# Experts of a grouped mixture in rounds of 32 rows over four column groups, with block transposes on VectorE

## What was changed

A round has 32 rows instead of 64. Gathers fetch quarter rows: partition 32g + s gets quarter g of row s, so that VectorE's transpose of 32 x 32 blocks brings features onto partitions and TensorE's transposes fall away, for the rows and for the hidden values. Both products go through four column groups of 32 with 256 output columns each. All further rounds of an expert come first, each complete (hidden and output product) before the next begins; then its main round. TensorE counts w1 and w3 used at the last hidden product and w2 at the last output product. VectorE multiplies each result by the gate as it leaves PSUM, so that the combination at the end of the layer is two operations per tile on VectorE and none on ScalarE. The routing tables have one column per round (64 in all) instead of eight per expert, and are built with bfloat16 one-hot matrices in two planes. Scatters write 128 quarter rows of 1 KB.

```diff
-SL = 64
+SL = 32
 RMAX = T // SL
+QW = 256
+NJ = 80
...
-        w2_v = A["moe_w2"].rearrange("l e (h p j) n -> (l e) p h (j n)", h=2, j=2)
+        w2_v = A["moe_w2"].rearrange("l e (p j) n -> (l e) p (j n)", j=4)
...
-                pool.dma_start(gB[:, :], src.partition_broadcast(P)).then_inc(s_gB, 16)
+                if ffn:
+                    for g in range(4):
+                        pool.dma_start(gC[32 * g:32 * g + 32, :], src[QW * g:QW * (g + 1)].partition_broadcast(32))\
+                            .then_inc(s_gB, 16)
+                else:
+                    pool.dma_start(gB[:, :], src.partition_broadcast(P)).then_inc(s_gB, 16)
...
-                    act_.activation(hx_[:, 0:256], PS[:, bank, 0:256], ACT.Sigmoid).then_inc(expo, 1)
-                def moves(hidT_, bank, transposed, moved, made, free, result, out):
-                    act.wait_ge(*transposed)
-                    act_.activation(hidT_, PS[:, 4, 0:256].rearrange("p (j s) -> p j s", j=2),
-                                    ACT.Copy).then_inc(moved, 1)
-                    act.wait_ge(*free)
-                    settle(act, idle)
-                    act.wait_ge(*made)
-                    act_.activation(result, PS[:, bank, :], ACT.Copy).then_inc(out, 1)
...
-                            further_moves(n)
+                            with act.Fori(1, rounds) as r:
+                                act.reg_add(extra_a, extra_a, 1)
+                                n = act.snap(extra_a, min_val=1, max_val=2 * NE * RMAX)
+                                sigmoids(4, (e_h, n), e_he)
                             act.drain()
-                        act.drain()
+                        piece = (MOE0, MOE1)[layer] + 3 * u
+                        sigmoids(u % 2, (piece_used, it * (3 * U) + (piece + 2)), s_he)
...
+                flat8 = slot_f.rearrange("p t k -> p (t k)")
+                vec.tensor_tensor(eqA, bc(io64[:, 0:SL].unsqueeze(1), 2 * TT, SL), bc(flat8.unsqueeze(2), 2 * TT, SL),
+                                  ALU.is_equal)
+                vec.tensor_tensor(B_b, bc(io64.unsqueeze(1), 2 * TT, 64),
+                                  bc(col_f.rearrange("p t k -> p (t k)").unsqueeze(2), 2 * TT, 64), ALU.is_equal)
+                dve.drain()
+                for v, plane in enumerate((hv, lv)):
+                    ins = vec.tensor_tensor(A_b[:, v, :, :], eqA,
+                                            bc(plane.rearrange("p t k -> p (t k)").unsqueeze(2), 2 * TT, SL), ALU.mult)
                 ins.then_inc(s_tab, 1)
...
-            def modulate(n_norm, rows_T, bank, rows, mod):
+            def by_feature(n_norm, source, rows_T, rows, mod):
                 dve.wait_ge(*rows)
-                src = PS[:, bank, :].rearrange("p (k s) -> p k s", k=KT)
-                vec.tensor_tensor(rows_T, src, bc(Acol[n_norm].unsqueeze(2), KT, SL), ALU.mult)
+                settle(dve, idle)
+                vec.transpose(xt.rearrange("p (k s) -> p k s", k=KT), source.rearrange("p (q k) -> p k q", k=KT))
+                dve.drain()
+                vec.tensor_tensor(rows_T, xt.rearrange("p (k s) -> p k s", k=KT),
+                                  bc(Acol[n_norm].unsqueeze(2), KT, SL), ALU.mult)
                 dve.drain()
                 vec.tensor_tensor(rows_T, rows_T, bc(Bcol[n_norm].unsqueeze(2), KT, SL), ALU.add).then_inc(mod, 1)
-            def activate(hx_, hidb_, bank, expo, hidden):
+            def activate(bank, expo, moved):
                 dve.wait_ge(*expo)
-                h1, h3 = PS[:, bank, 0:256], PS[:, bank, 256:512]
-                vec.tensor_tensor(hx_[:, 256:512], hx_[:, 0:256], h1, ALU.mult)
-                dve.drain()
-                vec.tensor_tensor(hidb_, hx_[:, 256:512], h3, ALU.mult).then_inc(hidden, 1)
+                vec.tensor_tensor(hp, hx, PS[:, bank, 0:P], ALU.mult)
+                dve.drain()
+                vec.tensor_tensor(hidb, hp.rearrange("p (q j) -> p j q", j=4),
+                                  PS[:, bank, P:2 * P].rearrange("p (q j) -> p j q", j=4), ALU.mult)
+                dve.drain()
+                vec.transpose(hidT, hidb).then_inc(moved, 1)
+            def results(bank, made, out, done):
+                dve.wait_ge(*made)
+                vec.tensor_tensor(out, PS[:, bank, 0:QW], gC, ALU.mult).then_inc(done, 1)
             def moe(layer):
                 b = layer * NE
                 n_norm = 2 * layer + 1
+                before = layer * (NE + U) // U
                 router(layer)
...
+                def further(n, rows, source, column):
+                    by_feature(n_norm, source, xgT_e, rows, e_sxt)
+                    activate(4, (e_he, n), e_ht)
                     dve.wait_ge(e_st, n * 16)
                     settle(dve, idle)
-                    vec.tensor_copy(icur_e, idx_i[:, ds(column, 1)])
-                def further_hidden(n):
-                    activate(hx_e, hidb_e, 3, (e_he, n), e_hid)
+                    vec.tensor_copy(icur_e, yidx[:, ds(column, 1)])
+                    results(5, (e_ym, n), ysb_e, e_y)
+                dve.wait_ge(g_in[0], 16 * (before + 1))
+                by_feature(n_norm, xg[0], xgT[:, 0], (g_in[0], 16 * (before + 1)), s_xt)
...
+                        activate(u % 2, (s_he, k), s_ht)
+                        v = (u + 1) % U
+                        by_feature(n_norm, xg[v], xgT[:, v % 2],
+                                   (g_in[v], it * 16 + 16 * (before + 1 + (u + 1) // U)), s_xt)
+                        dve.wait_ge(y_st[u], it * 16 + 16 * (1 + layer * NE // U))
+                        settle(dve, idle)
+                        vec.tensor_copy(icur[u], yidx[:, ds(c, 1)])
+                        vec.tensor_copy(gcur[u], gidx[:, ds(later, 1)])
+                        vec.tensor_copy(ghi[u], gidx[:, ds(later + 1, 1)])
                         dve.drain()
+                        piece = (MOE0, MOE1)[layer] + 3 * u
+                        results(2 + u % 2, (piece_used, it * (3 * U) + (piece + 3)), ysb[u], s_y)
...
-                c = ct[t % 2]
-                dve.wait_ge(s_y0, layer * TT + t + 1)
-                vec.scalar_tensor_tensor(out=c, in0=yk[t][:, 1, :], scalar=wk[:, 1, t:t + 1], in1=c,
-                                         op0=ALU.mult, op1=ALU.add)
-                dve.drain()
-                vec.tensor_tensor(c, c, gB[:, :], ALU.mult)
-                dve.drain()
-                vec.tensor_tensor(X[:, t, :], X[:, t, :], c, ALU.add).then_inc(s_comb, 1)
+                dve.wait_ge(y_in[t], 16 * (layer + 1))
+                for k in range(2):
+                    ins = vec.scalar_tensor_tensor(out=X[:, t, :], in0=yk[t][:, k, :], scalar=wk[:, t, k:k + 1],
+                                                   in1=X[:, t, :], op0=ALU.mult, op1=ALU.add)
+                    if k == 0:
+                        dve.drain()
+                ins.then_inc(s_comb, 1)
...
-            def transpose_rows(bank, source, rows, xt, base=0):
-                slots = slice(base, base + SL)
-                pe.wait_ge(*rows)
-                ten.matmul(PS[:, bank, 0:1], ident[slots, :], ident[slots, 0:1], start=True, stop=True)
-                for kt in range(KT):
-                    src = source.rearrange("p (q k) -> p k q", k=KT)[:, kt, :]
-                    ins = ten.transpose(PS[:, bank, kt * SL:(kt + 1) * SL], src, ident[slots, slots])
-                ins.then_inc(xt, 1)
-            def hidden_products(slot, rows_T, bank, mod, hm, weights):
+            def hidden_products(slot, rows_T, bank, mod, weights):
                 w13 = ring[:, slot:slot + 2, :].rearrange("p w (k f) -> p w k f", k=KT)
                 pe.wait_ge(*mod)
                 weights(0)
                 for kt in range(KT):
-                    for half in range(2):
-                        ins = mm(PS[SL * half:SL * half + SL, bank, :].rearrange("p (w f) -> p w f", w=2),
-                                 rows_T[:, kt, :], w13[:, :, kt, half * 256:(half + 1) * 256],
-                                 kt == 0, kt == KT - 1)
-                ins.then_inc(hm, 1)
-            def output_products(slot, hidb_, hidT_, bank, hidden, htm, moved, ym, weights):
-                w2 = ring[:, (slot + 2) % SLOTS, :].rearrange("p (h j n) -> p h j n", h=2, j=2)
-                pe.wait_ge(*hidden)
-                for j in range(2):
-                    ins = ten.transpose(PS[:, 4, j * P:(j + 1) * P],
-                                        hidb_.rearrange("p (q j) -> p j q", j=2)[:, j, :], ident[:, :])
-                ins.then_inc(htm, 1)
+                    for g in range(4):
+                        ins = mm(PS[SL * g:SL * g + SL, bank, 0:QW].rearrange("p (w f) -> p w f", w=2),
+                                 rows_T[:, kt, :], w13[:, :, kt, g * P:(g + 1) * P], kt == 0, kt == KT - 1)
+                return ins
+            def output_products(slot, bank, moved, weights):
```

(124 more changed lines are left out.)

327 lines of the change are left out of this document (98 added, 229 removed).

## The program it belongs to

```python
def moe_ffn(h, router_w, router_b, w1, w3, w2):
    ...
    scores = jax.nn.sigmoid(t.astype(F32) @ router_w.astype(F32))
    sel = (scores + router_b.astype(F32)).reshape(n_tok, N_GROUPS, EXPERTS_PER_GROUP)
    group_score = lax.top_k(sel, 2)[0].sum(-1)
    g_idx = jnp.argmax(group_score, axis=-1)
    in_group = jnp.take_along_axis(sel, g_idx[:, None, None], axis=1)[:, 0]
    _, local = lax.top_k(in_group, TOP_K)
    e_idx = g_idx[:, None] * EXPERTS_PER_GROUP + local
    gw = jnp.take_along_axis(scores, e_idx, axis=-1)
    gw = gw / jnp.sum(gw, axis=-1, keepdims=True)
    ...
    def run_block(args):
        xb, e = args
        hid = jax.nn.silu(xb @ w1[e]) * (xb @ w3[e])
        return hid @ w2[e]
    ...

def reference(...):
    for layer in range(DEPTH):
        mod = (jax.nn.silu(c) @ ada_w[layer] + ada_b[layer])[:, None, :]
        sh_m, sc_m, g_m, sh_f, sc_f, g_f = jnp.split(mod, 6, axis=-1)
        h = rms_norm(x, norm_mix[layer]) * (1.0 + sc_m) + sh_m
        ...
        x = (x + g_m * y).astype(x.dtype)
        h = rms_norm(x, norm_ffn[layer]) * (1.0 + sc_f) + sh_f
        x = (x + g_f * moe_ffn(h, router_w, router_b, moe_w1[layer], moe_w3[layer], moe_w2[layer])).astype(x.dtype)
    return x
```

## The kernel as it stood

| what | value |
|---|---|
| median of 3 runs | 1971.16 us (1968.91 to 1976.89) |
| span of the profiled execution | 1968.0 us (no time of its own is listed for it beside the span) |
| TensorE busy | 1588.1 us (81%) |
| VectorE busy | 454.2 us (23%) |
| ScalarE busy | 358.3 us (18%) |
| GpSimd busy | 249.7 us (13%) |
| hardware transfer queue of the weights | 487.05 MB, 63.4% of 16 DMA engines' span |
| software queue (gathers, scatters, rows) | 16368 packets, 33.13 MB, 4.9% |
| expert transfers (ring<-in_moe_w) | 192 of 2048 KB |

### Profiler output for the unedited kernel

One profiled execution on the slowest core, in us unless ns is written; L12 is line 12 of the kernel. 1 busy time (PEld: TensorE's weight loads), 2 busy tenths in 40 slices (PEclk: granted clock), 3 DMA queues, 4 the chain that ended last, 5 costly groups with the idle time before them and its releaser, 6 DMA issues.

```text
span 1968.0 us, 20134 instructions
## 1 busy us (share of the span) xinstructions
PE 1588.1 (81%) x6385; PEld 681.6 (35%) x6386; DVE 454.2 (23%) x1142; ACT 358.3 (18%) x713; POOL 249.7 (13%) x403
## 2 busy tenths in 40 slices
PE   5998978858887888888559998795787888887782
PEld 2433434323333333333223444442333333333330
DVE  1154062431111111111140411315111111111113
ACT  2237451300000000000133611202000000100001
POOL 3002230211111011111200000000111120111111
PEclk8999999879999999999869999896899999999986
DMA  8736810369999979899385212012599996999983
GB/s 252 277 137 224 301 44 28 119 267 410 401 412 378 375 271 404 325 415 423 151 320 192 86 54 86 0 43 97 228 405 385 354 394 259 379 412 414 405 371 133
DMA packets 98438, 522.98 MB, mean 266 GB/s; under 512 B 17404, under 2 KB 17568, under 8 KB 64592
## 3 DMA queue, kind: packets, MB, share of 16 engines
q1 hardware_dynamic: 81296, 487.05, 63.4%
q0 software_dynamic: 16368, 33.13, 4.9%
q10 hardware_dynamic: 720, 2.10, 0.3%
HBM read 519.56 MB, written 24.69 MB: 277 GB/s over the span
## 4 chain that ended last, share of the span: by engine, by line
PE 50%; issue 24%; DVE 9%; DMA 7%; ACT 4%; POOLq 2%; POOL 1%; DVEq 1%; PEldq 1%; SPq 1%; PEld 1%; ACTq 0%
PE PS L1613 47%; DMA ring<-in_moe_w 5%; DMA ring<-in_ada_w 1%; PEldq L1617 1%; PE PS L1807 1%; DVE cols L1275 1%; POOLq L630 1%; ACT S L973 1%; PE PS L1789 1%; PE PS L1662 1%; PEld PS L1613 1%; DVE S L1298 1%; DMA S<-xn_d,S 1%; POOL y_d L575 1%; DVE S L1451 1%
## 5 line engine op out<-in xcount | busy, mean ns | idle before, releaser
L1613 PE MATMUL PS<-ring,S 128*64 128x512 f32 (+1 forms) x3136 | 759.6, 626 | 137.5 <-issue 64.0
L1613 PEld LDWEIGHTS PS<-ring,S 128*64 128x64 f32 (+1 forms) x3136 | 258.2, 144 | 591.0 <-issue 548.2
L1613 PE MATMUL PS<-ring,hT 128*128 128x512 f32 (+1 forms) x800 | 300.3, 626 | 15.6 <-DVE hT L1444 9.3
L1449 DVE TENSOR_TENSOR S<-S,PS 128x256 f32<-128x256 f32 x64 | 26.9, 420 | 693.3 <-ACT S L969 693.3
L1613 PEld LDWEIGHTS PS<-ring,hT 128*128 128x128 f32 (+1 forms) x800 | 119.5, 178 | 184.5 <-issue 168.6
L1613 PE MATMUL PS<-hT,ring 128*128 128x512 f32 x384 | 171.0, 602 | 2.7 <-issue 2.7
L969 ACT ACTIVATE S<-PS 128x256 f32<-128x256 f32 x64 | 24.5, 383 | 586.5 <-PE PS L1613 586.5
L568 POOL TENSOR_TENSOR cols<-cols 128x1 f32<-128x1 f32 x72 | 13.7, 190 | 891.1 <-ACT S L978 724.0
L1613 PEld LDWEIGHTS PS<-hT,ring 128*128 128x128 f32 x384 | 73.4, 193 | 99.7 <-issue 98.9
L978 ACT ACTIVATE S<-PS 128x512 f32<-128x512 f32 x64 | 38.2, 597 | 274.7 <-PE PS L1613 274.7
L571 POOL DMA_INDIRECT S<-xn_d,S x78 | 75.1, 963 | 73.3 <-DVE S L1435 49.9
(11 more groups left out here) (292 smaller groups left out, 1064.2 us busy)
## 6 DMA issues: line engine op xcount, KB each, us to landing
ring<-in_moe_w SPq DMA_DIRECT2D x192, 2048.0 KB, 15.7
ring<-in_ada_w SPq DMA_DIRECT2D x24, 2048.0 KB, 17.3
ring<-in_od_w_in SPq DMA_DIRECT2D x6, 2048.0 KB, 19.3
ring<-in_ev_w_in SPq DMA_DIRECT2D x5, 2048.0 KB, 13.7
S<-y_d POOLq DMA_DIRECT2D x8, 1024.0 KB, 8.0
ring<-in_ev_w_out SPq DMA_DIRECT2D x2, 2048.0 KB, 8.5
xn_d<-S POOLq DMA_DIRECT2D x8, 512.0 KB, 6.0
ring<-in_od_w_out SPq DMA_DIRECT2D x2, 2048.0 KB, 8.3
```

Of the source, the lines that this page charges most:

```text
L1449: vec.tensor_tensor(hx_[:, 256:512], hx_[:, 0:256], h1, ALU.mult)
L1613: return ten.matmul(out, lhsT, rhs, start=first, stop=last)
```

## Measured

Change in run time: +0.66%.

The changed kernel takes 1985.01 us (median of 20 runs, 1969.53 to 1993.32) against 1972.1 us for the kernel before (median of 20 runs): a ratio of 1.0066, 95% interval 1.0042 to 1.009. It is slower by 0.7%, where 72 us less had been forecast.

What follows compares the result with a forecast made beforehand. The prediction took weight transfers to bound the expert stages. Dips -38 us, earlier queue restart -22, tail -12, combination -8 and small packets +8 summed to about -72 us, giving 1899 us, between 1862 and 1955.

Steps and rivals of the forecast that it cites:

- The step that failed: Expert stages: 1.5 rounds an expert, about 12 to 13 us, below 15.3, so TensorE keeps up and transfers set the pace.
- The pace: Expert stages: at 412 GB/s the 6.29 MB of an expert's weights take 15.3 us.
- the largest term (-38 us): Queue dips where TensorE falls behind and holds the ring's six slots, 25 and 21 us by layer: -38 us of 46.
- A term that was too small: Each round of an expert: 2 us of ScalarE and VectorE exposed.
- The rival, TensorE's clock: TensorE, idle twice a round, gets half its clock: about 2200 us, in part near 2030 us; slower had 0.09.
- The size of a round: Both four-group products of a 32-row round: 96 records at about 64 ns, 6.1 us, against some 11 us for 64 rows.
- The earlier restart of the queue (-22 us): Start of expert stages: slots freed 6 us sooner, shorter router and gather path about 5 us; -22 us in two layers.
- The tail (-12 us): End of layer 1's expert stage: TensorE's some 12 us of work after the last transfer, counted as -12 us.
- the combination (-8 us): Combination of the experts' results: one vector pass less a tile, -8 us.
- The small packets (+8 us): Gathers and scatters: four times as many small packets cost +8 us.

## Looking back

### Why the prediction was wrong

**The main cause.** The weight transfers set the pace of the expert stages only while TensorE's turns are even. The change cut the round to 32 rows; the routing then needs 30 further rounds (rounds of an expert besides its main one), not 6, and they fall on 23 of the 64 experts, 16 of them next to another. A turn, the time from the start of one expert to the start of the next, takes 20 to 22 us with two rounds, 31 us with three and 47 us with four, and frees its three slots only near its end. Beside it the ring of six slots has room for one more expert, 15 us of transfers, so the queue rests: 51 and 63 us in the two stages, where it had rested 24 and 22. With a bias in the router that gives every expert 32 rows, so that no further round runs, the changed kernel takes 1829 us and the kernel before 1902 us; with the real routing 1985 and 1972. The further rounds cost 156 us after the change and 71 us before it, and that difference of 85 us turned 72 us of gain into 13 us of loss.

**The step that failed: an average put in place of a sequence.** The prediction took 1.5 rounds an expert, 12 to 13 us of TensorE for each, and concluded that TensorE keeps up with 15.3 us of transfers and that 38 of 46 us of rests go. The number of rounds was right (94 for 64 experts, 1.47). The average of the turns by TensorE's own work was nearly right: 41 of 7 us, 17 of 21, 5 of 31 and one of 47 make 846 us, 13.2 us an expert. The conclusion was wrong. Forty-one experts are done in 7 to 10 us and TensorE then waits for weights; it can't work ahead on weights that aren't there, while 21 to 47 us of the others can't be hidden by one expert's transfers. The rests grew by 68 us instead of shrinking by 38.

**The pace, and 72 us by coincidence.** The 15.3 us an expert came from 412 GB/s, which is what all queues moved together. The weights alone took 16.1 us an expert in the kernel before with even routing and 15.4 us (15.8 in layer 1) in the changed one. This faster rate, which the prediction did not have, saves 30 us over 27 experts of each layer. With even routing the change gained 72 us by the medians, the very sum that had been forecast, but not for its reasons: neither kernel's queue has dips there (busy share 0.98 to 1.02 in windows of 40 us until the last transfers of a stage), so the largest term (-38 us) played no part. Of the 62 us between the two profiled executions 30 us are the rate, 10 us the stretch between the stages, 11 us TensorE's shorter work after the last transfer of each layer, and 5 us the end.

**A term that was too small: what a further round exposes.** The prediction gave each round 2 us of ScalarE and VectorE between TensorE's two products. That part was measured at 1.55 to 1.60 us. Left out was the turning of the rows: VectorE gets to a further round only after the previous expert's result has left PSUM, so TensorE stood for 4.3 to 5.0 us before the first further round, and about 2.4 us before a deeper one. Multiplying the main round's rows again, so that no further round waits for its own rows, took a turn of two rounds from 20.8 to 14.6 us and the kernel to 1907.7 us, 77 us less. Of the 6.2 us a turn, 4.3 are the wait and 1.7 the hidden product at the lower clock after it (5.35 us, not 3.66). That is one half of the cost of the further rounds. The other half was not taken apart by a run; with the rows at hand turns of three and four rounds still took 23 to 31 us and 35 us, against 15.4 us of transfers.

**Not forecast: pauses of TensorE in layer 1.** Every fourth expert in layer 1, at the start of a pass of its loop, TensorE can stand for 10.6 to 11.8 us though no wait is named, and then breaks off a hidden product. The kernel before has none of it, nor has layer 0. At two of these places (1575 and 1667 us) the weights had landed before the pause began; the pauses of 10.6 and 11.0 us and the 4 us by which each broken product is longer make some 30 us, an estimate. With even routing, where the queue covers most of it, layer 1's stage is 14 us longer than layer 0's (488.0 against 473.6 us; before the change 506.0 against 505.5). The queue that carries instructions moved 52 packets in this stage and 6 in that of layer 0 (6 and 6 before the change), and two or three of them lie in each of the pauses of 10.6 to 11.8 us. Idle matmuls added to TensorE's loop brought such pauses into layer 0 as well. That suggests that TensorE waits there for its own code; no run tested it. These pauses remain with even routing, so what they cost on top of a long turn is among the 156 us of the further rounds.

**The rival, TensorE's clock.** The prediction named as the way to slower that TensorE, pausing twice a round, would be granted half its clock. The pause inside a round did no harm: after it (1.55 us) the output product took 1.93 us in 92 of 94 rounds, its time at full clock. The waits for rows and for weights did: a hidden product after them takes 5.0 to 6.6 us in place of 3.66 (41 of the 88 that ran without a break took 3.66), and the granted clock was 0.74 to 0.96 in windows of 40 us. The Trainium skill ("TensorE: Matmul & The Clock Gate", section "Part 1: The HAM clock gate") has two levels, 1.2 GHz for an idle array and 2.4 GHz for a busy one; these durations agree with it. The clock does not set the time: with even routing the mean clock was lower (0.827, against 0.867) and the kernel faster by 156 us, since a round at half clock in an expert of one round still ends before its successor's weights land. In turns of several rounds the lower clock costs some 1.7 us each, at most 39 us for the 23 of them, an estimate. Idle matmuls in the pauses brought most hidden products to 3.66 us and no time that could be told (ratio 1.0039 against 1.0066, intervals overlapping), but they also brought the pauses without a named wait into layer 0, whose stage grew by 21 us while layer 1's shrank by 10, so the clock's share was not measured.

**The size of a round** was right: a round was forecast at 6.1 us from the adaLN products in four column groups, and took 3.66 + 1.93 = 5.6 us at full clock. At the lower clock, which more than half of the hidden products had, it took 7 to 8.5 us.

**The earlier restart of the queue (-22 us)** came in one layer. In layer 1 the first hidden product started 13.2 us earlier and the stretch between the stages was 11.6 us shorter. The slots were to come free 6 us sooner, from 9.75 us for the first hidden product before and 3.7 us after. But 9.75 us is its time at the lower clock (7.1 us at full clock), and after the change it ran at the lower clock too, 5.5 us, so 4 us were to be had. In layer 0 VectorE finished the tables 5.3 us earlier by the first gather's issue (408.5 against 413.8 us). But that gather took 7.3 us to land, with others issued behind it, against 3.4 us; and the first expert has two rounds, so its first slots came free at 435 us, 5 us later than before.

**The tail (-12 us) and the combination (-8 us).** From the last output product to the end 34.8 us passed instead of 37.8, which is all that is left of the 8: VectorE's part fell from 14.9 to 10.8 us, and the reading back began later after the last scatter. TensorE still worked on for some 13 us after the last transfer in layer 1, since the last but one expert there has two rounds; the 12 us did not come.

**The small packets (+8 us)** cost nothing that shows. In windows of 40 us in which the busy share of the DMA engines was 1.00 or more, all queues together moved 423 to 428 GB/s with quarter-row gathers beside the weights, against 366 to 422 before, and the software queue's packets fell from 16368 to 13904. By the Trainium skill ("DMA: Bandwidth & Descriptors", section "Bandwidth") one transfer of 16 MB, issued from GpSimd with the pair's other core idle, reached 425 GB/s; all queues together moved about as much here, 426. With even routing and w2's 16 KB pieces split in two again it was still 426 GB/s, so their length isn't the reason. What is was not found.

### What to carry to other kernels

Where work of uneven size eats from a prefetch ring, don't compare averages: list the turns, compare each with the transfers that the ring can hold beside it, and look for long turns next to one another. A smaller tile makes the common case cheaper and the rare case frequent; before taking it, count how many items will now need a second round and price that round with everything that must happen before its first matmul. A second round's inputs should be made ready while the item before it is still running, as those of the first are. Look in each pass of a loop, and in each layer, for pauses that no wait explains: here one layer had them and the other had not.

### What the runs showed of the hardware

- Four column groups of 32 columns run side by side in float32 with a weight load for each matmul: 64 records of 256 columns in 3.66 us, 57 ns a record, against 7.1 us for 32 records of 512 columns in two groups.
- Idle matmuls meant to keep TensorE's clock up are slow themselves when they start after a wait: 18 records of 256 columns took 6.70 us (10 such records 2.43 us where TensorE had just worked), which a pause of 4 to 5 us doesn't hold.
- All queues together moved 423 to 428 GB/s with the new gathers and scatters and 366 to 422 GB/s with the old ones, in windows of 40 us in which the DMA engines' busy share read 1.0 in both. A full share is not a full rate; this case leaves open what made the difference.
- A loop can stand still where the profile names no wait: TensorE paused for 10.6 to 11.8 us at starts of a pass over four experts, with two or three packets of the instruction queue in each pause. Adding nine idle matmuls an expert to the loop brought such pauses into the other layer as well (158 instruction packets instead of 76).
